# A spacer of 192 bytes between the weights' ring and the tiles behind it

### What is the reference?

```python
def swiglu(h, w1, w3, w2):
    return (jax.nn.silu(h @ w1) * (h @ w3)) @ w2          # 1024 -> 2816 -> 1024
...
    qkv, z, b_raw, a_raw, q_lat, kv_lat, k_pe, gate_a, gate_b = jnp.split(h @ w_in, offsets, axis=-1)
    y_a = gated_deltanet(qkv, z, b_raw, a_raw, gdn_conv, gdn_a_log, gdn_dt_bias, gdn_out_gain) @ w_branch_a
    y_b = mla(q_lat, kv_lat, k_pe, ...) @ w_branch_b
    y = jax.nn.sigmoid(gate_a) * y_a + jax.nn.sigmoid(gate_b) * y_b
    return y @ w_out
```

### What was edited?

A tile of 48 float32 per partition that nothing reads or writes is allocated behind `w_hi`. `ada_w` and every tile behind it lie 192 bytes higher; the weights' ring stays where it was. The moving tiles, which began 64 bytes past a multiple of 256 counted from the ring's begin, begin on one.

```diff
         self.w_lo = self.over("w_lo", 0, [P, SLOTS, UNIT, P], F32R)
         self.raw = sb("raw", [P, SLOTS, UNIT * P])
         self.w_hi = sb("w_hi", [P, SLOTS, UNIT, P], F32R)
+        sb("spacer", [P, 48])
         self.ada_w = sb("ada_w", [P, ADA_SLOTS, D])
         self.ada_raw = sb("ada_raw", [P, self.n_ada])
         self.x = sb("x", [P, KD, T])
```

### What does the profiler show before the change?

The page is one execution under the profiler, slowest core; times in us unless marked ns, Lnnn a source line. Parts: engine busy times, 40 slices in busy tenths (PEclk is TensorE's granted clock), DMA queues, the critical chain, the costliest instruction groups (busy, mean ns, idle before and its releaser), DMA issues.

```text
span 2891.9 us, 62197 instructions
## 1 busy us (share of the span) xinstructions
PE 2778.2 (96%) x24780; PEld 2701.5 (93%) x24780; DVE 2292.8 (79%) x3694; ACT 1494.6 (52%) x2523; POOL 456.7 (16%) x455
## 2 busy tenths in 40 slices
PE   5999989999999999999999999999999999999998
PEld 5999977999999998789999998899988999999998
DVE  7999776579978786666898898899878889777654
ACT  3446655564454465554545446544776644544542
POOL 0025011010110210200004011202047101102102
PEclk9999999999999999999999999999999999999999
DMA  8995403459967652235787894499421589675453
GB/s 336 368 369 199 154 14 120 154 187 343 342 224 292 227 175 75 75 113 179 273 335 252 308 332 166 148 340 337 160 96 64 192 305 347 213 271 211 139 184 129
DMA packets 173163, 632.29 MB, mean 219 GB/s; under 512 B 19216, under 2 KB 19600, under 8 KB 172560
## 3 DMA queue, kind: packets, MB, share of 16 engines
q1 hardware_dynamic: 124128, 450.82, 43.2%
q10 hardware_dynamic: 48816, 178.41, 17.1%
HBM read 628.10 MB, written 1.05 MB: 218 GB/s over the span
## 4 chain that ended last, share of the span: by engine, by line
PE 78%; DVE 13%; ACT 6%; issue 2%; DMA 1%; POOL 0%; ACTq 0%; DVEq 0%; SPq 0%; POOLq 0%
PE psum L608 23%; PE psum L609 23%; PE psum L610 23%; DVE w_lo L578 5%; DVE qkv L1468 1%; ACT w_hi L566 1%; DVE ada_w L658 1%; DVE xl L2753 1%; PE psum L1849 1%; ACT sm L2345 1%; PE psum L631 1%; DMA raw<-stream_dram 1%; PE psum L616 0%; DMA ada_w<-ada_dram 0%; PE psum L2522 0%
## 5 line engine op out<-in xcount | busy, mean ns | idle before, releaser
L608 PE MATMUL psum<-h_hi,w_hi 128*128 128x256 f32 (+1 forms) x4464 | 1255.5, 281 | 4.3 <-DVE w_lo L578 1.6
L610 PE MATMUL psum<-h_lo,w_hi 128*128 128x256 f32 (+1 forms) x4464 | 1247.6, 279 | 0.0
L609 PE MATMUL psum<-h_hi,w_lo 128*128 128x256 f32 (+1 forms) x4464 | 1247.5, 279 | 0.0
L578 DVE TENSOR_TENSOR w_lo<-raw,w_hi 128x1024 fp32r<-128x1024 f32 x852 | 1084.9, 1277 | 155.1 <-ACT w_hi L566 154.0
L566 ACT ACTIVATE w_hi<-raw 128x1024 fp32r<-128x1024 f32 x852 | 876.8, 1055 | 370.2 <-DMA raw<-stream_dram 183.3
L608 PEld LDWEIGHTS psum<-h_hi,w_hi 128*128 128x128 f32 x4464 | 840.7, 188 | 12.6 <-DVE h_lo L1216 5.4
L609 PEld LDWEIGHTS psum<-h_hi,w_lo 128*128 128x128 f32 x4464 | 841.4, 188 | 0.6 <-issue 0.5
L610 PEld LDWEIGHTS psum<-h_lo,w_hi 128*128 128x128 f32 x4464 | 840.4, 188 | 0.0
L609 PE MATMUL psum<-u_hi,w_lo 128*128 128x256 f32 x1584 | 441.5, 279 | 0.0
L610 PE MATMUL psum<-u_lo,w_hi 128*128 128x256 f32 x1584 | 441.4, 279 | 0.0
L608 PE MATMUL psum<-u_hi,w_hi 128*128 128x256 f32 x1584 | 441.1, 279 | 0.0
(11 more groups left out here) (458 smaller groups left out, 3563.2 us busy)
## 6 DMA issues: line engine op xcount, KB each, us to landing
raw<-stream_dram SPq DMA_DIRECT2D x852, 512.0 KB, 4.2
ada_w<-ada_dram ACTq DMA_DIRECT2D x328, 512.0 KB, 5.5
tmp<-c_dram ACTq DMA_DIRECT2D x8, 512.0 KB, 4.0
x<-x_dram SPq DMA_DIRECT2D x1, 1024.0 KB, 10.0
ctx_x<-ctx_dram ACTq DMA_DIRECT2D x1, 1024.0 KB, 4.7
means<-means_dram ACTq DMA_DIRECT2D x1, 1024.0 KB, 5.1
out_dram<-tmp SPq DMA_DIRECT2D x4, 256.0 KB, 2.4
const<-const_dram SPq DMA_DIRECT2D x1, 785.0 KB, 13.5
```

The lines of the kernel that those rows point to most:

```text
L578: p.nc.vector.tensor_tensor(p.w_lo[:, slot].rearrange("p k m -> p (k m)"), p.raw[:, slot], p.w_hi[:, slot].rearrange("p k m -> p (k m)").b ...
L608: mm(out, p.w_hi[:, slot, k], hi, start=start, stop=False, skip_group_check=skip)
L609: mm(out, p.w_lo[:, slot, k], hi, start=False, stop=False, skip_group_check=skip)
L610: return mm(out, p.w_hi[:, slot, k], lo, start=False, stop=stop, skip_group_check=skip)
```

### How long did it take before?

| | |
|---|---|
| time, median of 3 | 2887.86 us (2880.85 to 2889.33) |
| the profiled execution, its own time | 2893.72 us |
| its span | 2891.9 us |
| mean granted TensorE clock | 0.989 |
| busy share PE / DVE / ACT / POOL | 96% / 79% / 52% / 16% |
| HBM read | 628.10 MB, 218 GB/s over the span |

### Did it help?

Change in run time: +1.9%.

The changed kernel takes 2943.44 us (median of 4 runs, 2942.93 to 2945.98) against 2888.6 us before (median of 4): a ratio of 1.019, with a 95% interval of 1.0171 to 1.021, so it is slower. Against the 23 later runs of the kernel before (median 2883.36 us) it is 60 us. The profiled execution has a span of 2941.7 us, 49.8 us more than before, at the same mean granted clock (0.99 against 0.989) and with the same 62,197 instructions.

The account below looks back on a forecast made before the run. The prediction took TensorE, busy for 96% of the span, to set the end, so only the cost of one matmul mattered. Its likeliest change was 0 us of 2887.9, giving 2886 us, with 2830 to 2920 us as the range.

Parts of the forecast that it names:

- That TensorE sets the end: TensorE busy for 96% of the span; three split-product matmul lines hold 69% of the chain that ended last.
- so placement by itself does not choose between them: Matmul starts 0.113 us apart near 131 us, 0.1175 us near 1448 us, at one placement; taken as arguing for no change.
- The likeliest value of no change: Whole kernel: 0 us of 2887.9 changed, so 2886 us; chance 0.46 of landing within 0.3%.
- an upper bound of 2920 us: Whole kernel: the top of the predicted range of 2830 to 2920 us.
- the prediction's own 2970: Matmul stream: one step of 4.5 ns added on all 18,144 matmuls, 82 us, giving 2970 us.
- the slower end: Weights and moving tiles, starting alike, meet on the same memory part: 2970 us, or 2908 on a quarter; slower chance 0.24.
- one step of 4.5 ns: Matmul cadence: the amount per matmul that the new placement could lift or add.
- the sum: Whole kernel: likeliest 0 us of 2887.9, with about 60 us off or 20 to 82 us on as alternatives.
- The faster side: Three quarters of 18,144 matmuls on h and u lose the step: some 60 us go, 2828 us; faster chance 0.30.

Follow-up runs that it names:

- run 672: Not a follow-up run: "run" is a verb here; the same lines also execute 672 matmuls of 260 columns, so no change or time belongs to it.

### Why was the prediction wrong?

The main cause of the measured +55 us (2888.6 to 2943.4 us) is the cadence of the matmul stream, the distance from one matmul's start to the next. With weights and moving tiles starting at the same place modulo 256 bytes, TensorE's weight loads and its reads of the moving tile hinder each other, and a matmul of 256 columns starts every 120.0 ns in place of 113.3 or 117.8 ns. Shown by two runs: with all tiles of the changed kernel left in place and only TensorE's weight loads begun elsewhere in their slots (so that its products are of shifted weights), 64 bytes ahead of the moving tiles modulo 256, the time fell from 2943.4 to 2854.1 us; and with the spacer put ahead of the weights too, which restores the old distance at the new addresses, it was 2880.3 us.

- That TensorE sets the end, and that only the cost of one matmul was in question, was right. Its busy time grew by 52.5 us, while VectorE's split stayed at 1277 ns and the clock at 1.00 in the dense stretches.
- The step that failed was this: two cadences occur at one and the same placement, "so placement by itself does not choose between them; that argues for no change". Two values at one placement show that something else enters as well, not that placement has no say. The placement limits which cadences can occur. With the moving tiles' begin 64 bytes past the weights', modulo 256, they were 113.3 and 117.8 ns; with both at the same place 120.0 ns in 98% of the triples (the three matmuls on one weight tile); at 128 bytes 118.7 ns in the mean and never 113.3 ns. The likeliest value of no change rests on that step, and so does an upper bound of 2920 us, which leaves out the prediction's own 2970.
- The mechanism of the slower end was named: weights and moving tiles that start alike and meet. Only the equal start is shown; that they "meet on the same part of the memory" is not. Its size was taken wrongly, as one step of 4.5 ns (the difference of the two known cadences) on all 18,144 matmuls on h and u (82 us, 2970 us) or on a quarter (20 us, 2908 us). The cadence that came was a third one, 6.7 ns above the first and 2.2 ns above the second. The mean of a triple rose from 116.9 to 119.95 ns a matmul: 3.1 ns on 18,144 matmuls are an estimated 56 us, and on the whole dense stream an estimated 58 us.
- Not in the sum at all: an estimated 8 us of these came back, since TensorE waits less for others when it is slower; VectorE's split of the weights has 2% of the chain where it had 5%.
- One reading was off: the second cadence, put at 0.1175 us, is 117.8 ns over the 27 distances of its rows. The step of 4.5 ns agrees with 117.8, so no sum hangs on it.
- The faster side, three quarters of the matmuls on h and u brought down to 113.3 ns, did not belong to this placement, which had none there. In the run with the loads begun elsewhere half of the triples were at 113.3 ns.

The Trainium skill, in "SBUF — State Buffer", section "Who interferes with whom", gives TensorE two read ports, one for the moving operand and one for weight loads, and calls them independent. These runs differ: at equal starts the two reads of TensorE delay each other, 120.0 ns a matmul against 113.3 or 117.8 ns at 64 bytes, and the measurement decides. The Trainium skill's "TensorE: Matmul & The Clock Gate", section "Back-to-back issue gap", gives for an isolated matmul a warm gap of columns over 2.4 plus 2.5 ns, which for 256 columns is an estimated 109.2 ns, and says that in a stream with weight loads both together set the spacing. The traces agree: each matmul here loads new weights, and no cadence came below 113.3 ns.

### What carries over to other kernels?

Where TensorE is dense and each matmul loads new weights, read the distance between two starts over a dozen matmuls, not the duration of one, and compare it in several stretches: several values at the same shape and granted clock mean that something beside the columns is being paid. The distance of the weight tile to the moving tile modulo 256 bytes is then a thing to try, by one spacer; here, between 0 and 64 bytes, it was worth 2%, with moving tiles of 256 columns of float32. When one placement shows two cadences, ask what a new placement can add to the set, and keep the range wide enough for a value that the trace has not shown yet.

### What did the runs show of the hardware that was not expected?

- The cadence locks: whole stages run at one value, and it changes mostly at breaks of the stream. In the kernel before, the stretches at 113.3 ns run from 63 to 320 us and from 1853 to 2025 us with small breaks; nearly all else is at 117.8 ns. What picks the value at a break is open. The time of the kernel before varies, 2860 to 2898 us over 23 runs, and that of the changed kernel, which has one cadence, only from 2943 to 2946 us over 4 runs; that the shares of the cadences make this difference is likely but not shown, as one execution of each was profiled.
- At 2.4 GHz, 113.3, 117.8 and 120.0 ns are 272, 282.7 and 288 clock periods. The first and the last differ by 16. Sixteen columns of the moving tile are 64 bytes of a partition, which is also the step of the distances tried; whether that is more than chance is not shown.
- The cost is not even in the distance from moving tile to weight tile: 0 and 128 bytes are slow (120.0 and 118.7 ns in the mean, no triple at 113.3 ns), 64 and 192 are not (mean 116.9 and 117.3 ns). Distances that are no multiple of 64 were not tried.
- It is not the same for every shape. The same lines also run 672 matmuls of 260 columns, on moving tiles that begin where those of 256 columns do. Over some 190 triples of each trace these took 120.0 ns a matmul before and 118.9 ns in the changed kernel: four columns more, and the equal start did not slow them. Why is open.
